# Decode tokens of a gMLP spatial gate: transposed rows and block-diagonal products on TensorE, or small VectorE operations with broadcast weights

## The edit

The 32 decode tokens leave PE. `rep`, `vn2`, the products with `bd` and everything that feeds them (constants, clearing, evictions, masks) go. The 4x4 corners of the weights are loaded already repeated on all partitions (`w4`, 256 bytes per partition, one more transfer on SP per layer). DVE computes the gate of the decode tokens directly on `gv_T` and `u_T`, in nine operations after its spatial(0) in step 0. The decode values are written out from `gv_T` in the layout [128, 4, 32], as soon as they are normalised, by POOL. Two waits for that transfer move with the buffer that it reads: on ACT before `ptp[2]`, which lies on `gv_T`, and on DVE before the merged products of groups 2 and 3.

```diff
@@ bank_uses
-              ("vr2", 2), ("rep", 3), ("newS", 2), ... ("pTa0", 2), ("pTb0", 3),
-              ("pTn0", 1), ("kS3", 1), ("vn0", 2), ("vn1", 3), ("vn2", 2), ("sgu0", 3)]
+              ("vr2", 2), ("newS", 2), ... ("pTa0", 2), ("pTb0", 3),
+              ("pTn0", 1), ("kS3", 1), ("vn0", 2), ("vn1", 3), ("sgu0", 3)]
@@ PE, mix
-            pe.wait_ge(sgw_ready, L + 1)
-            claim(f"rep.{L}")
-            pe.matmul(bk(f"rep.{L}")[0:NS, 0:16]..., cst[:, C_REP:C_REP + NS], wmT[:, :, 0:4], ...)
...
-            rows(f"vn2.{L}", gv, 2)
@@ PE, spatial(g)
                 for t in range(2):
-                    pe.matmul(...)
-                pe.matmul(bk(nm)[:, SEQ:T], rows_a[:, 2, g * P:(g + 1) * P], bd[:, g, :], ...)
+                    mm = pe.matmul(...)
+                mm.then_inc(filled_of(nm), 1)
-            drained(f"rep.{L}")
-            for t in range(3):
+            pe.wait_ge(sgw_ready, L + 1)
+            for t in range(2):
                 drained(f"vn{t}.{L}")
@@ ACT, mix
             slot(14)
-            act.wait_ge(ra_zero, L + 1)
-            rows_out("vn", rows_a, 2)
@@ ACT, gates
-                            if k == 1:
-                                act.wait_ge(out_vn, 16 * (L + 1))
...
+                    if m == 2:
+                        act.wait_ge(out_vn, 16 * (L + 1))
@@ DVE, mix
-            rep = f"rep.{L}"
-            wait(fill(rep))
-            for g in range(4):
-                ...
-                i = dve.tensor_tensor(bd[0:NS, g, :]..., src, msk, ALU.mult)
-            i.then_inc(emptied_of(rep), 1)
@@ DVE, spatial(g)
-                                  sgb[:, g, :]..., ALU.add)
-                dve.tensor_tensor(tmp[:, SEQ:T]..., bk(nm)[:, SEQ:T]..., sgb[:, g, 0:DEC_T]..., ALU.add)\
-                    .then_inc(emptied_of(nm), 1)
+                                  sgb[:, g, :]..., ALU.add).then_inc(emptied_of(nm), 1)
                 wait(empty(nm))
-                return dve.tensor_tensor(u_t[:, g, :], u_t[:, g, :], tmp, ALU.mult)
+                return dve.tensor_tensor(u_t[:, g, 0:SEQ], u_t[:, g, 0:SEQ], tmp[:, 0:SEQ], ALU.mult)
+            def by_token(a, j0=0):
+                return a.rearrange("p g (b t) -> p g b t", b=DEC_B)[:, :, :, j0:DEC_T]
+
+            def sample_gating():
+                v, u = by_token(gv[:, :, SEQ:T]), by_token(u_t[:, :, SEQ:T])
+                for j in range(DEC_T):
+                    n = DEC_T - j
+                    to = mixed_j if j else mixed
+                    step(dve.tensor_tensor(to[:, :, :, j:], v[:, :, :, j:j + 1].broadcast_to([P, 4, DEC_B, n]),
+                                           w4[:, j, :, j:].unsqueeze(2).broadcast_to([P, 4, DEC_B, n]), ALU.mult))
+                    if j:
+                        step(dve.tensor_tensor(mixed[:, :, :, j:], mixed[:, :, :, j:], mixed_j[:, :, :, j:], ALU.add))
+                step(dve.tensor_tensor(mixed[:], mixed[:], sgb[:, :, 0:DEC_T].unsqueeze(2).broadcast_to(...), ALU.add))
+                dve.tensor_tensor(u, u, mixed[:], ALU.mult)
@@ DVE, gates
+                if g == 2 and kind == "a":
+                    dve.wait_ge(out_vn, 16 * (L + 1))
...
                 if n == 0:
                     spatial(0)
+                    sample_gating()
@@ SP, behind unit 28 of a layer
+                    sp.dma_start(w4[:]..., A["sgu_w4"][L].unsqueeze(0).broadcast_to([P, 64])).then_inc(ld_sw, 16)
@@ POOL
-        pool.memset(bd[:], 0.0)
...
-            pool.wait_ge(*fill(f"ln2.{L}"))
-            pool.memset(rows_a[:, 2, :], 0.0).then_inc(ra_zero, 1)
-            pool.wait_ge(*empty(f"vn2.{L}"))
-            pool.dma_start(A["new_sv"][L], rows_a[0:NS, 2, :]).then_inc(out_vn, 16)
+            pool.wait_ge(vn_ready, L + 1)
+            pool.dma_start(A["new_sv"][L], gv[:, :, SEQ:T]).then_inc(out_vn, 16)
```

More of the change, by code:

```diff
@@ L42 @@
 C_REP = C_TRIL + 128
-C_BD = C_REP + 32
-C_BLOCKW = C_BD + 32
+C_BLOCKW = C_REP
 C_ALL = C_BLOCKW + 4
@@ L69, in constants @@
     c[:, C_TRIL:C_TRIL + P] = p[:, None] <= p[None, :]
-    for j in range(DEC_T):
-        c[j, C_REP + np.arange(NS)[np.arange(NS) % DEC_T == j]] = 1.0
-    c[:NS, C_BD:C_BD + NS] = (k[:, None] // DEC_T == k[None, :] // DEC_T)
     c[:, C_BLOCKW:C_BLOCKW + 4] = np.arange(1, 5)
@@ L223, in layer @@
         u += [("kS0", 0), ("vr0", 2), ("vr1", 3), ("kS1", 1),
-              ("vr2", 2), ("rep", 3), ("newS", 2), ("kS2", 0), ("ln1", 3), ("ln2", 3), ("pTa0", 2), ("pTb0", 3),
-              ("pTn0", 1), ("kS3", 1), ("vn0", 2), ("vn1", 3), ("vn2", 2), ("sgu0", 3)]
+              ("vr2", 2), ("newS", 2), ("kS2", 0), ("ln1", 3), ("ln2", 3), ("pTa0", 2), ("pTb0", 3),
+              ("pTn0", 1), ("kS3", 1), ("vn0", 2), ("vn1", 3), ("sgu0", 3)]
         for n in range(HEADS + 2):
@@ L327, in build @@
     sqs = sb("square_sums", [P, T])
-    bd = sb("sgu_blockdiag", [P, 4, NS])
+    w4 = sb("sgu_w_first", [P, DEC_T, 4, DEC_T])
+    mixed = sb("sample_mixed", [P, 4, DEC_B, DEC_T])
+    mixed_j = sb("sample_product", [P, 4, DEC_B, DEC_T])
     stat = sb("stat", [P, 96])
@@ L389, in build @@
     pt_zero = sem("new_probs_zero")
-    ones_ready, ra_zero = sem("ones_ready"), sem("new_rows_zero")
+    ones_ready = sem("ones_ready")
     q_shifted, k_shifted = sem("q_shifted"), sem("k_shifted")
@@ L614, in mix @@
             rows(f"vr2.{L}", work, 2)
-            pe.wait_ge(sgw_ready, L + 1)
-            claim(f"rep.{L}")
-            pe.matmul(bk(f"rep.{L}")[0:NS, 0:16].rearrange("p (g i) -> p g i", g=4), cst[:, C_REP:C_REP + NS],
-                      wmT[:, :, 0:4], start=True, stop=True).then_inc(filled_of(f"rep.{L}"), 1)
             w_in_half(14)
@@ L657, in spatial @@
                 for t in range(2):
[L658 to L661, removed]
-            drained(f"rep.{L}")
-            for t in range(3):
+                    mm = pe.matmul(bk(nm)[:, t * P:(t + 1) * P], rows_a[:, t, g * P:(g + 1) * P], wmT[:, g, :],
+                                   start=True, stop=True)
+                mm.then_inc(filled_of(nm), 1)
+            pe.wait_ge(sgw_ready, L + 1)
+            for t in range(2):
                 drained(f"vn{t}.{L}")
@@ L1315, in mix @@
             lo(m + 11)
-            dve.wait_ge(ld_sw, 16 * (L + 1))
+            dve.wait_ge(ld_sw, 32 * (L + 1))
             tril = cst[:, C_TRIL:C_TRIL + P].unsqueeze(1).broadcast_to([P, 4, P])
@@ L1392, in mix @@
             slot(5)
-            rep = f"rep.{L}"
-            wait(fill(rep))
-            for g in range(4):
-                src = bk(rep)[0:NS, 4 * g:4 * g + 4].unsqueeze(1).broadcast_to([NS, DEC_B, DEC_T])
-                msk = cst[0:NS, C_BD:C_BD + NS].rearrange("p (b i) -> p b i", b=DEC_B)
-                i = dve.tensor_tensor(bd[0:NS, g, :].rearrange("p (b i) -> p b i", b=DEC_B), src, msk, ALU.mult)
-            i.then_inc(emptied_of(rep), 1)
             slot(6)
@@ L1466, in spatial @@
                                   bk(nm)[:, 0:SEQ].rearrange("p (t i) -> p t i", t=2),
[L1467 to L1470, removed]
-                    .then_inc(emptied_of(nm), 1)
-                wait(empty(nm))
-                return dve.tensor_tensor(u_t[:, g, :], u_t[:, g, :], tmp, ALU.mult)
+                                  sgb[:, g, :].unsqueeze(1).broadcast_to([P, 2, P]), ALU.add).then_inc(emptied_of(nm), 1)
+                wait(empty(nm))
+                return dve.tensor_tensor(u_t[:, g, 0:SEQ], u_t[:, g, 0:SEQ], tmp[:, 0:SEQ], ALU.mult)
[10 more added lines that the diff above has]
+                        step(dve.tensor_tensor(mixed[:, :, :, j:], mixed[:, :, :, j:], mixed_j[:, :, :, j:], ALU.add))
+                step(dve.tensor_tensor(mixed[:], mixed[:], sgb[:, :, 0:DEC_T].unsqueeze(2).broadcast_to([P, 4, DEC_B, DEC_T]),
+                                       ALU.add))
+                dve.tensor_tensor(u, u, mixed[:], ALU.mult)
             dve.wait_ge(ld_sb, 16 * (L + 1))
@@ L1711, in _ @@
                     sp.dma_start(wmT[:], A["sgu_w"][L]).then_inc(ld_sw, 16)
+                    sp.dma_start(w4[:].rearrange("p j g i -> p (j g i)"),
+                                 A["sgu_w4"][L].unsqueeze(0).broadcast_to([P, 64])).then_inc(ld_sw, 16)
                 if L and n == b + load_after(0):
@@ L1817 @@
 _OUTS = [("y", (P, KD, T)), ("new_k", (DEPTH, P, 4, T)), ("new_v_p", (DEPTH, SEQ, 512)), ("new_mk", (DEPTH, P, 4, MEM)),
-         ("new_mv", (DEPTH, MEM, 512)), ("new_v_s", (DEPTH, NS, 512)), ("new_sv", (DEPTH, NS, 512))]
+         ("new_mv", (DEPTH, MEM, 512)), ("new_v_s", (DEPTH, NS, 512)), ("new_sv", (DEPTH, P, 4, NS))]
 def feature_major(rows):
@@ L1838, in laid_out @@
     a["sgu_w"] = np.asarray(inputs["sgu_w"]).transpose(0, 3, 1, 2)
+    a["sgu_w4"] = a["sgu_w"][:, :DEC_T, :, :DEC_T].reshape(DEPTH, -1)
     a["const"] = constants()
@@ L1862 @@
             k[:, SEQ:].reshape(DEPTH, DEC_B, DEC_T, 8, HD), o["new_v_s"].reshape(DEPTH, DEC_B, DEC_T, 8, HD),
-            o["new_sv"].reshape(DEPTH, DEC_B, DEC_T, 512))
```

(1 more changed line is left out.)

## The computation

```python
v_n = layer_norm(gelu(a_v), ln_g, ln_b)
y_a = gelu(a_u) * chunk_spatial_gate(v_n, s_w, s_b)

def chunk_spatial_gate(v, w, b):      # chunks of 128 positions, 4 groups of 128 channels
    wm = w * tril(ones(128, 128))
    y = einsum('gij,bcjgd->bcigd', wm, vr) + b.T[None, None, :, :, None]
```

## Baseline

| | |
|---|---|
| median of 3 runs | 1502.76 us (1501.92 to 1504.27) |
| profiled execution, first to last instruction (its span) | 1500.0 us |
| PE busy | 1480.7 us, 99% |
| weight loads of PE busy | 1427.1 us, 95% |
| DVE busy | 892.1 us, 59% |
| ACT busy | 700.8 us, 47% |
| POOL busy | 100.1 us, 7% |
| chain that ended last | PE 92%, DVE 3%, DMA 3%, ACT 1%, issue 1% |
| mean granted clock of TensorE | 0.998 of full speed |

### Its profile

How to read it: one execution, slowest core, us unless ns; L and a number is a source line. 1 busy time by engine, 2 the same in 40 slices (tenths; PEclk the granted TensorE clock), 3 DMA queues, 4 the chain that set the end, 5 groups by cost and what they waited for, 6 DMA issues and landing times.

```text
span 1500.0 us, 28831 instructions
## 1 busy us (share of the span) xinstructions
PE 1480.7 (99%) x12100; PEld 1427.1 (95%) x12100; DVE 892.1 (59%) x1200; ACT 700.8 (47%) x922; POOL 100.1 (7%) x193
## 2 busy tenths in 40 slices
PE   7999999999999999999999999999999999999997
PEld 7999999999888999999999999999998889999997
DVE  6676446666644776554565664565675547755544
ACT  6454335456643454443454443443575435544442
POOL 0000001240022000000000000012300210000000
PEclk9999999999999999999999999999999999999999
DMA  6555658796698445445544556687966955444552
GB/s 244 187 177 190 192 173 317 262 345 205 225 346 292 168 156 168 169 159 161 172 162 163 182 185 190 204 307 272 356 229 215 362 199 190 163 161 169 157 163 93
DMA packets 107170, 316.03 MB, mean 211 GB/s; under 512 B 13408, under 2 KB 13408, under 8 KB 106912
## 3 DMA queue, kind: packets, MB, share of 16 engines
q1 hardware_dynamic: 94320, 273.62, 54.5%
q0 software_dynamic: 12576, 40.51, 7.5%
q10 hardware_dynamic: 144, 0.05, 0.0%
HBM read 306.00 MB, written 5.77 MB: 208 GB/s over the span
## 4 chain that ended last, share of the span: by engine, by line
PE 92%; DVE 3%; DMA 3%; ACT 1%; issue 1%; SPq 0%; DVEq 0%; ACTq 0%
PE res L483 82%; PE gb L571 2%; PE gb L562 2%; DMA wraw<-in_w_in 2%; PE res L505 2%; PE gb L544 1%; DVE wlo L1169 1%; ACT whi L845 1%; PE gb L726 1%; PE gb L697 1%; PE gb L717 0%; DMA wraw<-in_w_o 0%; PE gb L517 0%; DMA wraw<-in_ffn_w 0%; PE gb L688 0%
## 5 line engine op out<-in xcount | busy, mean ns | idle before, releaser
L1169 DVE TENSOR_TENSOR wlo<-wraw,whi 128x1024 fp32r<-128x1024 f32 (+2 forms) x447 | 510.6, 1148 | 509.0 <-ACT whi L845 507.3
L483 PE MATMUL res<-norm_hi,whi 128*128 128x288 f32 x2176 | 651.4, 299 | 7.6 <-DVE wlo L1162 6.5
L845 ACT ACTIVATE whi<-wraw 128x1024 fp32r<-128x1024 f32 (+2 forms) x447 | 441.4, 993 | 447.2 <-PE res L483 367.3
L483 PE MATMUL res<-norm_lo,whi 128*128 128x288 f32 x2176 | 642.5, 295 | 0.0
L483 PE MATMUL res<-norm_hi,wlo 128*128 128x288 f32 x2176 | 640.5, 294 | 0.0
L483 PEld LDWEIGHTS res<-norm_hi,whi 128*128 128x128 f32 x2176 | 408.6, 188 | 19.7 <-issue 11.4
L483 PEld LDWEIGHTS res<-norm_hi,wlo 128*128 128x128 f32 x2176 | 410.3, 189 | 0.0
L483 PEld LDWEIGHTS res<-norm_lo,whi 128*128 128x128 f32 x2176 | 409.4, 188 | 0.5
L483 PE MATMUL res<-h_hi,whi 128*128 128x288 f32 x1024 | 304.3, 297 | 1.1 <-DVE h_lo L1607 1.1
L483 PE MATMUL res<-h_lo,whi 128*128 128x288 f32 x1024 | 302.1, 295 | 0.0
L483 PE MATMUL res<-h_hi,wlo 128*128 128x288 f32 x1024 | 301.3, 294 | 0.0
(11 more groups left out here) (211 smaller groups left out, 1046.1 us busy)
## 6 DMA issues: line engine op xcount, KB each, us to landing
wraw<-in_ffn_w SPq DMA_DIRECT2D x239, 512.0 KB, 3.5
wraw<-in_w_in SPq DMA_DIRECT2D x96, 512.0 KB, 5.4
wraw<-in_ffn_w SPq DMA_DIRECT2D x32, 384.0 KB, 3.3
page_Q<-in_cache_k POOLq DMA_DIRECT2D x48, 256.0 KB, 7.1
page_Q<-in_cache_k SPq DMA_DIRECT2D x40, 256.0 KB, 5.9
page_Q<-in_cache_v SPq DMA_DIRECT2D x40, 256.0 KB, 5.6
wraw<-in_w_mem_kv SPq DMA_DIRECT2D x16, 512.0 KB, 3.5
page_Q<-in_cache_v POOLq DMA_DIRECT2D x32, 256.0 KB, 6.6
```

The costliest lines, as they stand in the source:

```text
L483: mm = pe.matmul(res[:, 2 * s + c, 0:n], w_, m_, start=begin and k == 0 and j == 0, stop=end and k == kh - 1 and j == 2)
L845: act.activation(whi[n % NH][:, 0:kh, :], wraw[n % NR][:, 0:kh, :], ACT.Copy).then_inc(hi_done, 1)
L1169: dve.tensor_tensor(wlo[n % NR][:, 0:kh, :], wraw[n % NR][:, 0:kh, :], whi[n % NH][:, 0:kh, :].bitcast(F32), ALU.subtract).then_inc(lo_don ...
```

## Measured

The edit hardly moved the run time (+0.20%).

| | before | changed |
|---|---|---|
| median | 1501.49 us (19 runs, 1500.71 to 1504.27) | 1505.21 us (19 runs, 1502.32 to 1507.41) |
| profiled execution, span | 1500.0 us | 1503.5 us (its own time 1505.21) |
| PE busy | 1480.7 us | 1479.9 us |
| ratio | | **1.0020**, 95% interval 1.0013 to 1.0027 |

What follows compares the result with a forecast made beforehand. PE, busy 99%, was taken as the bound, with DVE's late release of bank 2 outweighing saved PE work: 1500.0 + 2.0 = 1502.0 span, plus 2.8 gives 1504.8 us; range 1501.2 to 1507.8, the case's own 1503.3 to 1507.8.

Steps and rivals of the forecast that it cites:

- its +0.7: Total change if the nine DVE gating operations take 1.85 us; given as the low end of the case's own range.
- How much earlier the detour ends: DVE's spatial(0), 0.26 us earlier net: rep's removal 0.36, ACT's second weight copy about 0.2, short-piece decode write 0.3 later.
- What DVE gets: Nine gating operations on DVE after spatial(0) cost 2.5 us; each spatial(g) shortens from 0.92 to 0.80 us.
- the size rule: DVE tensor_tensor cost: 1.02 ns per element plus 165 ns fixed, giving 2.27 us for the nine operations before gaps.
- Where it ends: PE's pair_scores(2) waits 1.6 us for bank 2 from DVE and passes at 356.49, 1.0 us later than before.
- The step that failed: After pair_scores(2), no later PE wait in the step swallows the delay, 1.0 us per layer.
- The second layer: Built like the first, so the same delay again, making +2.0 us for both layers.
- Costed at nothing: The w4 load on SP, POOL's longer issue of the decode write and the moved ACT and DVE waits: zero.
- rivals, 1: Decode values' 512 short pieces delay unit 102's weights: sum +3.0 us or more, +7.2 (1510) at the bound; chance 0.16.
- Rival 2: DVE is not in the way: gating of 1.5 us or less removes PE's delay; 1501.5 if wholly clear; chance 0.12.
- Rival 3: Whole PE saving, 2.7 us, comes through because unit 102 also lands earlier: 1500.1 us; chance 0.06.
- Rival 4: Delay is won back later, as a slower PE lets the saturated queue catch up: near 1502.8 us; chance 0.08.

Runs made afterwards that it cites:

- experiment 6: Changed kernel with POOL's write of the decode values issued late, after the q_blockdiag clearing, behind the landing of unit 102: 1505.75 us, ratio 1.0024 to the kernel before.
- experiment 1: Changed kernel with the nine decode operations moved to DVE's idle time before the weight copy of unit 102: 1500.34 us against 1501.94 before, ratio 0.9994.
- Experiment 9: Changed kernel with the nine operations in DVE's idle stretch and two spatial groups per PSUM bank: 1498.79 us, ratio 0.9971 to before; run again 1497.72 us, 0.9972.

## Review

### Why the prediction was right, and where it was not

The direction and the mechanism held; the measured +3.0 us is one and a half times the forecast +2.0. The time itself, 1505.21 us, is only 0.4 above the forecast 1504.8, but that is partly luck: the forecast started from 1502.76, the median of three runs, and with the 1501.49 of the nineteen it would have been 1503.5. The lower end of the prediction's own range is a slip as well: its +0.7 gives 1503.5, not 1503.3. By its steps, in the first layer:

- *How much earlier the detour ends.* Forecast 0.26 us. DVE's spatial(0) starts at 349.88 in place of 350.12, 0.24 earlier. ACT's second copy stands at 343.36, on its landing, as worked out. The 0.3 for the short pieces can't be told from the scatter of the landing.
- *What DVE gets.* Forecast 2.5 us from start to start, measured 2.47 (350.67 to 353.14). The three free dimensions (not four, as the prediction has it) and the operands repeated with a stride of zero cost nearly nothing beyond the size rule: 0.29, 0.26, 0.23 and 0.22 us for 128, 96, 64 and 32 elements, where the rule gives 0.30, 0.26, 0.23 and 0.20. The Trainium skill's 58 + N cycles (VectorE: DVE Perf Modes, errata table) would have 0.19 us for the 128, so the measurement decides against it. The prediction passed over the page's own remark beneath that table, that the row comes out too low and that (N + 151) / 0.96 ns holds for an fp32 tensor_tensor; that gives 0.29 us for the 128, and the trace agrees. spatial(0) takes 0.79, forecast 0.80.
- *Where it ends.* Bank 2 free at 356.41 and PE past it at 356.55, forecast 356.44 and 356.49. So PE was 1.14 us late, forecast 1.0, and waited 1.85, forecast 1.6 (it arrives a little earlier than 354.85).
- *The step that failed* is the sentence after it: "After that the chain runs on PE and on what PE releases". It took PE's products behind the wait at full clock. In the profiled first layer they ran at half clock at first and lost 1.6 us by it, and in 11 of 19 runs the mean clock shows the like. The eight runs at full clock have a median of 1503.9, 2.4 us above before. So the term missing from the sum is a cost of idleness itself: 1.5 to 1.6 us in the three profiles where it was read, times how often it strikes.
- *The second layer* was forecast to be like the first, +1.0 us. In the profile it added 0.7: SP issued the load of unit 102 2.6 us later than before (1070.84 against 1068.20), but ACT's copy started only 2.1 later (1083.90 against 1081.81). Such a difference lies within what the landing moves between executions.
- *Costed at nothing:* the w4 load, POOL's write and the moved waits show no wait in the profile. POOL's issue of the write took 0.73 us, and POOL then waited for 10.6 us.

Of the rivals, 1 is refuted by experiment 6. Rival 2 was not this kernel, but experiment 1 is what it describes, by moving the operations and not by their price. Rival 3 was thought to be at most 2.7 us of gain, since unit 102 sets DVE's pace. Experiment 9 gets 4.3 us with unit 102 landing as late as ever, by taking away the banks' dependence on DVE. Rival 4 is excluded by the 2.8 us that stand at 550.09; the second layer's 0.7 leaves room for a few tenths of it.

Open: why the first layer or the second is struck in a given run. The length of the waits alone does not say it. In the repetition of the changed kernel the clock fell behind waits of 1.28 and 1.85 us in the first layer and stayed up behind 2.02 and 1.84 in the second; in experiment 6 it fell behind 0.58 and 1.84 and stayed up behind 1.18 and 1.85. Between executions of one kernel the landing of unit 102 moves by a microsecond or so, and PE's waits with it; no run here controls that.

### What to carry to other kernels

PE busy for 99% does not mean that work taken from PE is a gain: look for the one place where PE waits, and price every added operation by whose buffer it holds back. Put small operations where their engine already waits, after their inputs are there and before their reader wants them; the same nine cost some 3 us in one place and nothing that can be seen in the other. After removing work, see what it set free (here half of each bank), for the gain may be in that.

### What the hardware did that was not expected

Behind waits of PE of 1.35 and 1.85 us, with four microseconds of full work between them, TensorE's clock was granted at half when it came back, and in experiment 1 behind a single one of 1.81 us. The Trainium skill (TensorE: Matmul & The Clock Gate, on oscillation in real kernels) has, as its abstract rule, a longer idle gap than any of these. Here the clock fell behind the shorter ones, by the runs' mean clock in 11 of 19 runs of one kernel and 6 of 10 in the repetition, and in none of 22 once the gaps were filled. An idle gap of PE thus cost its length and, often but not always, 1.6 us more.
